# A two-layer hybrid decoder block on eight cores: rebuilding the opening, one engine for all low parts, a new job list

## The chip, the cores and the metric

The kernel runs on the 8 NeuronCores of one Trainium2 chip as one program, with other data on each core. The metric is the device time in microseconds of the slowest core.

## The reference

For 512 tokens of width 1024 (float32), two layers follow each other:

```python
cs = silu(c)
for layer in (0, 1):
    shift, scale, gate = split(cs @ ada_w[layer] + ada_b[layer], 3)
    h = rms_norm(x, ln_g[layer]) * (1 + scale) + shift
    y = even_mixer(h) if layer == 0 else odd_mixer(h)
    x = x + gate * y
```

The even mixer projects h with w_in (1024 x 3072) into aq, ak, av, az (block-sparse attention with 8 heads of 64) and bx, bz (mLSTM with 4 heads of 128 behind a causal convolution), and its output goes through w_out (1024 x 1024). The odd mixer projects into u, v, z (3072 columns), norms v, mixes it over positions in chunks of 128 with a masked 128 x 128 matrix for each of 8 groups, and computes (u * mixed * silu(z)) @ w_out.

## The kernel before

**Division.** A core owns 64 of the 512 tokens. In layer 0 a pair of cores works on the same 128 tokens and on all that come ahead of them (a window of 512 with zeros in front); in layer 1 each core takes its own 64. No core talks to another. Each core reads all weights: 32 half chunks of 1 MB (4 k-tiles of 128 rows x 512 columns, the list HALVES), and the modulation matrix: its shift and scale columns of layer 0 as `ada_first`, four quarters of 256 columns, two blocks of 1 MB each, the rest as `ada`, eight pieces of two blocks.

**Arithmetic.** A main product of layer 0 (and cv0, cv1 of layer 1) is made of three matmuls in the rounded type float32r: hi x hi, hi x lo and lo x hi. ScalarE rounds a weight block into w_hi (`split_hi`, L864 to L869), VectorE subtracts that from the block into w_lo (`split_lo`, L1155 to L1160), in two operations of 1024 columns each. Three pairs of such blocks exist (SPLIT), so w_hi of half w waits until half w - 3 is used. One half, 17, has its low part made by GpSimd (LOW_ON_POOL, L434 to L440). The last twelve halves (cu, cz, y1) are used as they are, in float32.

**Order.** `plan()` (L74 to L102) is a list of jobs written out by hand; each engine walks it and issues its own part of each job, in this order. The order in which blocks are loaded (STREAM) follows from the same list. SyncE loads them into a ring of 5 places (L346 to L367); a load waits until the block five places before it has been used: for an `ada` or `ada_first` block its sums, for a block that is split the second half of its low part. Three of the late blocks are loaded by ScalarE's queue outside the ring (`early`). PSUM banks 0 to 3 hold the main products, banks 4 to 7 go round among all smaller products.

**The opening.** x arrives transposed in two loads. `stats`: ScalarE squares it, VectorE adds pairs, TensorE sums with a matrix of ones (L480 to L486), `rstd`: 1/sqrt by Ln and Exp on ScalarE and a refinement of three operations on VectorE. `pre`, q, which: the sums of quarter q for shift (0) or scale (1); silu(c) stands in column 0 of 32 columns of c_pad, so that four tiled matmuls at a time add up into rows 0, 32, 64 and 96 of a bank (L500 to L510); ScalarE copies the bank to `ada_row` (L851 to L855). `premod` turns this into columns by matmuls against ones (L512 to L519), and VectorE makes mod (shift) and gain from it (L1113 to L1121). `xn`: x times rstd in place (L1103 to L1105). `h`: ScalarE writes h_hi = gain * xn + mod rounded (L857 to L862); VectorE computes the same exactly and subtracts h_hi (L1144 to L1153). `fold` multiplies the gate weights of the mLSTM with the block-diagonal matrices that GpSimd builds (L388 to L402). `gpart`, w, a are the main matmuls of bx with half w and k-tiles 2a and 2a + 1, 24 each; `gemm` is a whole job of 12.

**Later.** `ada`, n sums piece n (L776 to L784), `mod`, n turns a shift or scale piece of layer 1 into columns (L521 to L527). `y0a` and `y0b` are the output of layer 0; `evacuate` multiplies by the gate and adds to x in xres (L1178 to L1185), `x1` norms it, `h1t` turns it. `vnorm`, `spat`, `z1`, `z1t` are the gating unit of layer 1, `gate1` its gate.

```python
STREAM.append(("split", _job[1], 0))
...
last = STREAM[n - RAW]
...
low_ready(sp, last[1], 1)
```

## Time and profile before

| | |
|---|---|
| median of 3 runs | 246.81 us (246.59 to 246.93) |
| profiled execution | 247.85 us |
| its span, slowest core (core 3) | 246.1 us |
| spans of the cores | 238.7 to 246.1 us |
| TensorE busy | 224.0 us (91%) |
| VectorE busy | 137.1 us (56%) |
| ScalarE busy | 114.3 us (46%) |
| GpSimd busy | 32.3 us (13%) |
| read from HBM | 63.66 MB, 260 GB/s over the span |

PE is TensorE's matmuls, PEld its weight loads, DVE VectorE, ACT ScalarE, POOL GpSimd, SPq SyncE's queue. A matmul's end is modelled, so the starts of matmuls tell more than their durations. PEclk is the granted clock of TensorE as a share of full speed. The page's slices are 6.15 us each. Stated times are from the span's start on core 3, if no other core is named.

### The profile page before, as it was taken

The page shows a single profiled execution, that of the slowest core. Times are in us where ns is not written, and L with a number is a line of the kernel's source. Part 1 is how long each engine was busy: PE and PEld are TensorE (multiplying, and loading weights), DVE is VectorE, ACT ScalarE, POOL GpSimd, SP SyncE. Part 2 cuts the span into 40 slices and gives each one's busy share as a digit, 9 for nine tenths or more (in the row PEclk, how much of TensorE's full clock was granted, in tenths as well). Part 3 has the DMA queues.
Part 4 walks back from the last instruction along what each step waited for, and adds up shares of the span by engine and source line. Part 5 has one row for each costly group of instructions (what it writes and reads, how often), then busy time and mean ns, then how long its engine had stood idle before and what let it go on. Part 6 is the DMA issues. An engine that isn't in the chain of part 4 may idle for free.

```text
span 246.1 us, 3352 instructions; the slowest of 8 cores (238.7 to 246.1 us)
## 1 busy us (share of the span) xinstructions
PE 224.0 (91%) x1245; PEld 153.0 (62%) x1245; DVE 137.1 (56%) x274; ACT 114.3 (46%) x195; POOL 32.3 (13%) x62
## 2 busy tenths in 40 slices
PE   0294999999999999999999999999999789999983
PEld 0133867778885855688767679668887248733330
DVE  0347274378779904449654457768678776330302
ACT  2456050528364506566458924645646369053000
POOL 4598100010000000000000100000201600034000
PEclk9999556999988899999999999999999958888999
DMA  6999999789969918796278464596396899999931
GB/s 162 286 324 341 357 328 364 217 241 310 337 238 345 353 64 310 214 340 236 99 257 348 158 264 170 172 297 260 101 306 192 285 285 313 344 345 330 358 134 43
DMA packets 9408, 64.13 MB, mean 261 GB/s; under 512 B 1072, under 2 KB 1200, under 8 KB 1968
## 3 DMA queue, kind: packets, MB, share of 16 engines
q1 hardware_dynamic: 8064, 57.94, 69.7%
q10 hardware_dynamic: 720, 3.89, 4.8%
q0 software_dynamic: 608, 2.10, 2.8%
q8 instruction: 10, 0.16, 0.3%
q14 instruction: 6, 0.05, 0.1%
HBM read 63.66 MB, written 0.26 MB: 260 GB/s over the span
## 4 chain that ended last, share of the span: by engine, by line
PE 83%; DMA 7%; DVE 4%; issue 2%; ACT 1%; SPq 1%; DVEq 0%; ACTq 0%
PE bank L562 43%; PE bank L588 10%; DMA raw<-ada_first 7%; PE bank L782 5%; PE bank L690 3%; PE bank L508 3%; PE bank L517 2%; PE bank L735 2%; PE bank L753 2%; PE bank L672 1%; PE bank L682 1%; PE bank L525 1%; DVE at_h_hi L1185 1%; PE bank L738 1%; PE bank L763 1%
## 5 line engine op out<-in xcount | busy, mean ns | idle before, releaser
L562 PE MATMUL bank<-w_hi,h_hi 128*128 128x512 f32 x120 | 50.1, 418 | 0.0
L1084 DVE TENSOR_TENSOR w_lo<-raw,w_hi 128x1024 fp32r<-128x1024 f32 x38 | 44.7, 1220 | 9.7 <-ACT w_hi L828 9.6
L562 PE MATMUL bank<-w_hi,h_lo 128*128 128x512 f32 x120 | 48.2, 402 | 0.0
L562 PE MATMUL bank<-w_lo,h_hi 128*128 128x512 f32 x120 | 48.2, 401 | 0.0
L828 ACT ACTIVATE w_hi<-raw 128x1024 fp32r<-128x1024 f32 x40 | 40.0, 1056 | 14.7 <-PE bank L562 12.2
L562 PEld LDWEIGHTS bank<-w_hi,h_hi 128*128 128x128 f32 x120 | 23.6, 196 | 7.6 <-issue 3.0
L562 PEld LDWEIGHTS bank<-w_lo,h_hi 128*128 128x128 f32 x120 | 23.5, 196 | 5.1
L562 PEld LDWEIGHTS bank<-w_hi,h_lo 128*128 128x128 f32 x120 | 23.5, 196 | 4.4
L828 ACT ACTIVATE ada_row<-bank 128x256 f32<-128x256 f32 (+1 forms) x16 | 7.9, 498 | 24.8 <-PE bank L508 15.8
L588 PE MATMUL bank<-raw,bx_kt 128*64 128x512 f32 x72 | 17.4, 631 | 0.7 <-ACT bx_kt L828 0.7
L782 PE MATMUL bank<-raw,c_pad 128*32 128x512 f32 x128 | 16.0, 612 | 1.4 <-DMA raw<-ada 1.4
L485 PE MATMUL bank<-at_h_hi,ones 128*128 128x512 f32 x8 | 6.6, 1002 | 10.9 <-DVE at_h_hi L1094 10.9
L562 PE MATMUL bank<-h_hi,w_hi 128*128 128x512 f32 x32 | 14.0, 438 | 0.0
L562 PE MATMUL bank<-h_lo,w_hi 128*128 128x512 f32 x32 | 13.6, 426 | 0.0
L562 PE MATMUL bank<-h_hi,w_lo 128*128 128x512 f32 x32 | 13.5, 421 | 0.0
L508 PE MATMUL bank<-raw,c_pad 128*32 128x256 f32 x128 | 9.6, 445 | 3.4 <-DMA raw<-ada_first 3.4
L588 PEld LDWEIGHTS bank<-raw,bx_kt 128*64 128x64 f32 x72 | 5.8, 145 | 10.8 <-issue 9.8
L445 POOL TENSOR_SCALAR_AFFINE_SELECT wts<-wts 128x512 f32<-128x512 f32 x1 | 0.6, 634 | 83.6 <-ACT wts L950 83.6
L861 ACT ACTIVATE h_hi<-act,mod,gain 128x512 fp32r<-128x512 f32 x8 | 6.1, 808 | 11.4 <-DVE act L1105 7.0
L485 PEld LDWEIGHTS bank<-at_h_hi,ones 128*128 128x128 f32 x8 | 2.4, 318 | 14.1 <-issue 11.8
L508 PEld LDWEIGHTS bank<-raw,c_pad 128*32 128x32 f32 x128 | 4.2, 124 | 8.2 <-issue 6.9
L782 PEld LDWEIGHTS bank<-raw,c_pad 128*32 128x32 f32 x128 | 3.3, 110 | 8.6 <-issue 6.0
(246 smaller groups left out, 339.9 us busy)
## 6 DMA issues: line engine op xcount, KB each, us to landing
raw<-weights SPq DMA_DIRECT2D x29, 1024.0 KB, 8.8
raw<-ada SPq DMA_DIRECT2D x16, 1024.0 KB, 7.0
raw<-ada_first SPq DMA_DIRECT2D x8, 1024.0 KB, 13.4
act<-x_t SPq DMA_DIRECT2D x2, 1024.0 KB, 9.2
act<-weights ACTq DMA_DIRECT2D x1, 1024.0 KB, 5.6
act<-ln_gb POOLq DMA_DIRECT2D x2, 512.0 KB, 6.3
vals_probs<-weights ACTq DMA_DIRECT2D x1, 1024.0 KB, 7.0
pt_a<-weights ACTq DMA_DIRECT2D x1, 1024.0 KB, 11.7
```

The source lines that it names most:

```text
L485: last = pe.matmul(b[:, :], ones[:, :], sq[:, 2 * n, :], start=n == 0, stop=n == KT // 2 - 1)
L508: last = pe.matmul(b[32 * j:32 * j + 32, 0:QC], c_pad[:, k, :], block[:, k, :], start=k < 4, stop=k >= 4, tile_position=(0, 32 * j))
L517: last = pe.matmul(b[:, 2 * which + n:2 * which + n + 1], ada_row[:, which, P * n:P * n + P], ones[:, 0:1], start=True, stop=True)
L562: last = pe.matmul(b[:, :], lhs, rhs, start=first and i == 0 and n == 0, stop=final and i == KH - 1 and n == 2)
L588: last = pe.matmul(b[OWN_T * side:OWN_T * side + OWN_T, :], left[:, place[0], place[1]], block[:, 2 * kk + side, :], start=IS_FIRST[w] and ...
L690: last = pe.transpose(b[:, P * q:P * q + P], src(q), ident[:, :])
L735: pe.matmul(b[:, :], qt[r, h // 2, :], kt[r, h // 2, :], start=True, stop=False, tile_position=(DA * e, 0))
L753: last = pe.matmul(b[DA * e:DA * e + DA, 0:P], vatt[:, t, P * p + DA * e:P * p + DA * e + DA], pt[p][:, t, P * e:P * e + P], start=t == 0, ...
L782: last = pe.matmul(b[32 * j:32 * j + 32, :], c_pad[:, KH * kh + j, :], raw[:, s, j, :], start=kh == 0, stop=kh == 1, tile_position=(0, 32 ...
L828: return nc.scalar.activation(dst, src, ACT.Copy)
L861: nc.scalar.activation(h_hi[:, k, :], act[:, k, :], ACT.Identity, bias=mod[:, 0, k:k + 1], scale=gain[:, 0, k:k + 1]).then_inc(h_hi_ready, 1)
L1084: return v_e.tensor_tensor(dst, whole, hi.bitcast(F32), ALU.subtract)
```

## The change

- Shift and scale sums of a quarter share one bank. c_pad gets a 33rd column and silu(c) stands in column 1, so that c_at(k, row) puts it in column 0 or 1 of the 32. The job is `pre`, q with both blocks; `premod` is two matmuls against two columns of gate_sel, which add the four partial rows and keep shift and scale apart. In layer 1 the pieces 2 and 3, and 4 and 5, are paired in the same way (PAIRS), so `mod` 3 and `mod` 5 and the jobs `ada` 3 and 5 go.
- A tile of h takes three operations: VectorE computes x * gain * rstd, ScalarE adds mod and rounds, VectorE computes (x + mod) - h_hi. Before it were four.
- TensorE starts with 16 matmuls of ones with ones (WARM).
- GpSimd builds gate_sel first and makes each block-diagonal matrix of four heads in one operation; it makes no low parts, half 17 goes to VectorE.
- The job list is ordered anew (only the new one is shown; before it is `plan()` above). In the opening the order of loads becomes: both blocks of quarter 0, w 0, both of quarter 1, w 1, quarter 2, quarter 3, w 2.

```diff
...
-LOW_ON_POOL = (17,)
+WARM = 16
+PAIRS = (2, 4)
...
+    return [("warm",), ("stats",), ("pre", 0), ("premod", 0), ("fold",), ("rstd",), ("xn", 0, 2), ("h", 0, 2),
+            ("part", 0, 0), ("part", 0, 1), ("pre", 1), ("premod", 1), ("xn", 2, 4), ("h", 2, 4), ("gpart", 0, 0),
+            ("part", 1, 0), ("pre", 2), ("premod", 2), ("part", 1, 1), ("pre", 3), ("xn", 4, 6), ("gpart", 0, 1),
+            ("h", 4, 6), ("premod", 3), ("xn", 6, 8), ("h", 6, 8), ("gpart", 1, 0), ("split", 2), ("split", 3),
+            ("gpart", 1, 1), ("gemm", 2, 0), ("split", 4), ("gemm", 3, 0), ("split", 5), ("ada", 0), ("split", 6),
+            ("conv", 0), ("gemm", 4, 0), ("gemm", 5, 0), ("mv", 0), ("mv", 1), ("conv", 1), ("gemm", 6, 0),
+            ("ada", 1), ("conv", 2), ("conv", 3), ("gemm", 6, 1), ("gemm", 6, 2), ("gate", 0), ("split", 7),
+            ("xc",), ("gemm", 6, 3), ("split", 8), ("gates",), ("gemm", 7, 0), ("split", 9), ("gemm", 7, 1),
+            ("gemm", 7, 2), ("gtok",), ("mv", 2), ("lf",), ("gate", 1), ("mv", 3), ("ada", 2), ("cum",), ("mq",),
+            ("arow",), ("split", 10), ("gemm", 7, 3), ("mqk",), ("gemm", 8, 0), ("mcol",), ("split", 11),
+            ("gemm", 9, 0), ("knorm",), ("azt",), ("gemm", 10, 0), ("mod", 2), ("split", 12), ("qt",), ("bzt",),
+            ("mb",), ("gemm", 10, 1), ("kt", 0), ("mst", 0), ("gemm", 10, 2), ("kt", 1), ("kt", 2), ("kt", 3),
+            ("s", 0), ("s", 1), ("gemm", 10, 3), ("mpv", 0), ("p", 0), ("mst", 1), ("mst", 2), ("p", 1),
+            ("ptr", 0), ("s", 2), ("s", 3), ("ada", 4), ("p", 2), ("ptr", 1), ("p", 3), ("mst", 3), ("split", 13),
+            ("ptr", 2), ("s", 4), ("s", 5), ("p", 4), ("mpv", 1), ("gemm", 11, 0), ("mpv", 2), ("mpv", 3),
+            ("p", 5), ("ptr", 3), ("mnt",), ("ptr", 4), ("s", 6), ("s", 7), ("mnv",), ("mstat",), ("gemm", 11, 1),
+            ("gemm", 11, 2), ("p", 6), ("p", 7), ("ptr", 5), ("mnorm",), ("gemm", 11, 3), ("hbt",), ("early", 20),
+            ("mod", 4), ("pv", 0), ("ptr", 6), ("ptr", 7), ("y", 4, 8), ("pv", 1), ("pv", 2), ("split", 14),
+            ("pv", 3), ("y", 0, 2), ("y", 2, 4), ("early", 21), ("split", 15), ("gemm", 12, 0), ("gemm", 13, 0),
+            ("split", 16), ("split", 17), ("gemm", 14, 0), ("gemm", 15, 0), ("x1",), ("ada", 6), ("ada", 7),
+            ("h1t", 0), ("xsel",), ("h1t", 1), ("split", 18), ("gemm", 16, 0), ("plain", 22), ("split", 19),
+            ("plain", 23), ("gemm", 17, 0), ("gemm", 18, 0), ("gemm", 19, 0), ("early", 24), ("plain", 25),
+            ("vnorm",), ("plain", 26), ("gemm", 20, 0), ("gemm", 21, 0), ("gemm", 22, 0), ("gemm", 23, 0),
+            ("gemm", 24, 0), ("plain", 27), ("gemm", 25, 0), ("plain", 28), ("plain", 29), ("spat",),
+            ("gemm", 26, 0), ("plain", 30), ("gemm", 27, 0), ("z1",), ("plain", 31), ("z1t",), ("gate1",),
+            ("gemm", 28, 0), ("gemm", 29, 0), ("gemm", 30, 0), ("gemm", 31, 0)]
...
 STREAM = []
 for _job in SCHED:
     if _job[0] == "pre":
-        STREAM.append(_job)
+        STREAM += [(*_job, 0), (*_job, 1)]
     elif _job[0] == "ada":
-        STREAM += [(*_job, 0), (*_job, 1)]
+        STREAM += [("ada", _n, _kh) for _n in range(_job[1], _job[1] + 1 + (_job[1] in PAIRS)) for _kh in range(2)]
     elif _job[0] == "plain":
         STREAM.append(("plain", _job[1], 0))
-    elif _job[0] in ("split", "hi") or (_job[0] == "part" and _job[2] == 0):
+    elif _job[0] == "split" or (_job[0] == "part" and _job[2] == 0):
         STREAM.append(("split", _job[1], 0))
 PLACE = {item: n for n, item in enumerate(STREAM)}
 
...
+USED = {0: ("premod", 2), 1: ("premod", 3), 2: ("gate", 1), 4: ("gate", 0), 6: ("mod", 4), 7: ("mod", 2)}
+def row_of(n):
+    return n // 2 % 2 if n in PAIRS else n % 2
...
-        c_pad = sb("c_pad", [P, KT, 32])
+        c_pad = sb("c_pad", [P, KT, 33])
...
-            if w in LOW_ON_POOL:
-                eng.wait_ge(pool_lo_ready, 2 * LOW_ON_POOL.index(w) + part + 1)
-            else:
-                eng.wait_ge(w_lo_ready, 2 * (w - sum(p < w for p in LOW_ON_POOL)) + part + 1)
+            eng.wait_ge(w_lo_ready, 2 * w + part + 1)
+        def c_at(k, row):
+            return c_pad[:, k, 1 - row:33 - row]
...
-                        sp.wait_ge(psum_ready, READY[last])
+                        if last[2]:
+                            sp.wait_ge(psum_ready, READY[("pre", last[1])])
+                        else:
+                            sp.wait_ge(pre_block, last[1] + 1)
-                        sp.wait_ge(psum_ready, READY[last[0:2]])
+                        if last[1] in PAIRS:
+                            sp.wait_ge(ada_block, PAIRS.index(last[1]) + 1)
+                        else:
+                            sp.wait_ge(psum_ready, READY[("ada", last[1] - (last[1] - 1 in PAIRS))])
...
-                    for h in range(MH):
-                        last = pool.tensor_tensor(dst[:, m, h, :].rearrange("p (b o) -> p b o", o=4),
-                                                  small[:, m, h:h + 1, :].to_broadcast((P, 32, 4)),
-                                                  block_diag.rearrange("p (b o) -> p b o", o=4), ALU.mult)
+                    last = pool.tensor_tensor(dst[:, m, :, :].rearrange("p h (b o) -> p h b o", o=4),
+                                              small[:, m].unsqueeze(2).to_broadcast((P, MH, 32, 4)),
+                                              block_diag.rearrange("p (b o) -> p b o", o=4).unsqueeze(1).to_broadcast(
+                                                  (P, MH, 32, 4)), ALU.mult)
...
+            def warm():
+
+                b = fresh(pe, ("stats",))
+                pe.wait_ge(consts, 1)
+                for _ in range(WARM):
+                    pe.matmul(b[:, 0:P], ones[:, :], ones[:, :], start=True, stop=True)
...
-            def quarter_sums(q, which):
-
-                b = fresh(pe, ("pre", q, which))
+            def quarter_sums(q):
+
+                b = fresh(pe, ("pre", q))
                 pe.wait_ge(c_ready, 1)
-                s = landed(pe, ("pre", q, which))
-                block = raw[:, s, :, :].rearrange("p k n -> p (k n)").rearrange("p (k n) -> p k n", k=KT)
-                for k in range(KT):
-                    j = k % 4
-                    last = pe.matmul(b[32 * j:32 * j + 32, 0:QC], c_pad[:, k, :], block[:, k, :], start=k < 4,
-                                     stop=k >= 4, tile_position=(0, 32 * j))
+                for which in range(2):
+                    s = landed(pe, ("pre", q, which))
+                    block = raw[:, s, :, :].rearrange("p k n -> p (k n)").rearrange("p (k n) -> p k n", k=KT)
+                    for k in range(KT):
+                        j = k % 4
+                        last = pe.matmul(b[32 * j:32 * j + 32, 0:QC], c_at(k, which), block[:, k, :],
+                                         start=which == 0 and k < 4, stop=which == 1 and k >= 4, tile_position=(0, 32 * j))
+                    if which == 0:
+                        last.then_inc(pre_block, 1)
                 last.then_inc(psum_ready, 1)
-                for which in range(2):
-                    after_emptied(pe, ("pre", q, which))
-                    for n in range(2):
-                        last = pe.matmul(b[:, 2 * which + n:2 * which + n + 1], ada_row[:, which, P * n:P * n + P],
-                                         ones[:, 0:1], start=True, stop=True)
+                after_emptied(pe, ("pre", q))
+                pe.wait_ge(sel_ready, 1)
+                for n in range(2):
+                    last = pe.matmul(b[:, 2 * n:2 * n + 2], ada_row[:, q % 2, P * n:P * n + P], gate_sel[:, 0:2],
+                                     start=True, stop=True)
...
-            def quarter_out(q, which):
-                b = product(act_e, ("pre", q, which))
-                if q:
-                    act_e.wait_ge(psum_ready, READY[("premod", q - 1)])
-                copy(ada_row[:, which, 0:QC], b[:, 0:QC]).then_inc(emptied["act"], 1)
+            def quarter_out(q):
+                b = product(act_e, ("pre", q))
+                if q >= 2:
+                    act_e.wait_ge(psum_ready, READY[("premod", q - 2)])
+                copy(ada_row[:, q % 2, 0:QC], b[:, 0:QC]).then_inc(emptied["act"], 1)
-                act_e.wait_ge(mod_ready, k0 // 2 + 1)
-                    nc.scalar.activation(h_hi[:, k, :], act[:, k, :], ACT.Identity, bias=mod[:, 0, k:k + 1],
-                                         scale=gain[:, 0, k:k + 1]).then_inc(h_hi_ready, 1)
+                    nc.scalar.activation(h_hi[:, k, :], act[:, k, :], ACT.Identity, bias=mod[:, 0, k:k + 1]).then_inc(
+                        h_hi_ready, 1)
...
+                dve.wait_ge(mod_ready, k0 // 2 + 1)
-                    v_e.tensor_tensor(act[:, k, :], act[:, k, :], rstd, ALU.mult).then_inc(xn_ready, 1)
+                    v_e.scalar_tensor_tensor(out=act[:, k, :], in0=act[:, k, :], scalar=gain[:, 0, k:k + 1], in1=rstd,
+                                             op0=ALU.mult, op1=ALU.mult).then_inc(xn_ready, 1)
...
+            def columns_out(label, layer, k0, n):
+                b = product(dve, label)
+                two = b[:, 0:2 * n].rearrange("p (k w) -> p w k", w=2)
+                r = KT * layer + k0
+                v_e.tensor_tensor(mod[:, layer, k0:k0 + n], two[:, 0, :], col("shift_b", r, n), ALU.add)
+                g = gain[:, layer, k0:k0 + n]
+                v_e.scalar_tensor_tensor(out=g, in0=two[:, 1, :], scalar=1.0, in1=col("scale_b", r, n), op0=ALU.add,
+                                         op1=ALU.add).then_inc(emptied["dve"], 1)
+                after_emptied(dve, label)
+                v_e.tensor_tensor(g, g, col("ln_g", r, n), ALU.mult).then_inc(mod_ready, 1)
...
-                dve.wait_ge(mod_ready, k0 // 2 + 1)
-                    dve.wait_ge(xn_ready, k + 1)
-                    v_e.tensor_scalar(act[:, k, :], act[:, k, :], gain[:, 0, k:k + 1], mod[:, 0, k:k + 1], ALU.mult,
-                                      ALU.add).then_inc(h_exact, 1)
-                for k in range(k0, k1):
-                    dve.wait_ge(h_exact, k + 1)
-                    minus(h_lo[:, k, :], act[:, k, :], h_hi[:, k, :]).then_inc(h_ready, 1)
+                    v_e.scalar_tensor_tensor(out=h_lo[:, k, :], in0=act[:, k, :], scalar=mod[:, 0, k:k + 1],
+                                             in1=h_hi[:, k, :].bitcast(F32), op0=ALU.add, op1=ALU.subtract).then_inc(h_ready, 1)
...
```

## Rows read from the trace of the kernel before

**Rows 1.** Span and mean granted TensorE clock of the cores.

```profile
...
core 0: 238.7 us, clock 0.957
...
core 3: 246.1 us, clock 0.924
...
core 7: 245.5 us, clock 0.929
...
```

**Rows 2.** Page of core 3: busy tenths of TensorE and its granted clock.

```profile
...
PE   0294999999999999999999999999999789999983
...
PEclk9999556999988899999999999999999958888999
...
```

**Rows 3.** Chain of waits, core 3: start us, duration us, what.

```profile
...
3.44 18.36 DMA raw<-ada_first
...
27.60 1.70 PE bank L517 x8
...
34.66 8.46 PE bank L562 x24
...
46.10 5.59 PE bank L562 x24
...
54.67 19.84 PE bank L562 x84
...
144.11 0.79 PE bank L525 x8
...
```

**Rows 4.** Windows, core 3: length, PE, PEld, DVE, ACT, POOL busy, clock, DMA share, GB/s.

```profile
...
20.00:44.00 24.00, 22.07 (x132) 16.99 (x136) 13.54 (x26) 6.09 (x10) 4.74 (x12) 0.64 0.99 346
...
0.00:44.00 44.00, 29.67 (x156) 19.81 (x160) 18.36 (x33) 14.54 (x23) 18.05 (x49) 0.81 0.94 308
...
70.00:86.00 16.00, 16.00 (x74) 11.77 (x73) 15.01 (x24) 9.17 (x13) 0.00 (x0) 0.83 0.88 303
60.00:180.00 120.00, 120.00 (x693) 89.24 (x692) 78.87 (x170) 65.01 (x120) 2.92 (x5) 0.98 0.69 240
...
```

**Rows 5.** Timeline of TensorE, last column matmuls of the opening: core 0, then core 7.

```profile
49.88 1.18 PE L517 MATMUL bank<-ones,ada_row 128*128 128x1 f32 x8
...
55.38 1.18 PE L517 MATMUL bank<-ones,ada_row 128*128 128x1 f32 x8
```

**Rows 6.** Tile act, core 3, first 60 us: duration ns min/median/max, first and last start.

```profile
...
L1105 DVE TENSOR_TENSOR act<-act,pt_a x8: 680/683/685, 29.7 to 52.8; 128x512 f32<-128x512 f32 x8
L861 ACT ACTIVATE h_hi<-act,mod,gain x8: 798/808/817, 30.5 to 55.9; 128x512 fp32r<-128x512 f32 x8
L1149 DVE TENSOR_SCALAR act<-act,gain,mod x8: 546/547/548, 31.4 to 56.8; 128x512 f32<-128x512 f32 x8
L1084 DVE TENSOR_TENSOR h_lo<-act,h_hi x8: 682/684/685, 32.5 to 57.9; 128x512 fp32r<-128x512 f32 x8
...
```

**Rows 7.** Timeline of core 3, opening.

```profile
...
13.15 5.88 POOL L399 TENSOR_TENSOR wbd_q<-cols,num 128x128 f32<-128x128 f32 x12
...
21.89 0.69 DVE L1080 SCALAR_TENSOR_TENSOR pt_a<-pt_a 128x512 f32<-128x512 f32 x1
...
21.93 1.07 PE L508 MATMUL bank<-raw,c_pad 128*32 128x256 f32 x16 [3.41 <-DMA raw<-ada_first]
...
```

**Rows 8.** Timeline of core 3, SyncE's DMA issues.

```profile
...
24.97 0.44 SPq L367 DMA_DIRECT2D raw<-weights  x1
...
```

**Rows 9.** Page groups: low parts on VectorE.

```profile
...
L1084 DVE TENSOR_TENSOR w_lo<-raw,w_hi 128x1024 fp32r<-128x1024 f32 x38 | 44.7, 1220 | 9.7 <-ACT w_hi L828 9.6
...
```

**Rows 10.** Groups by line, core 3, 190 to 204 us: xcount, busy us, mean ns, idle.

```profile
...
L439 POOL TENSOR_TENSOR w_lo<-raw,w_hi 128x1024 fp32r<-128x1024 f32 x2 | 5.2, 2594 | 12.3 <-ACT w_hi L828 12.3
L1185 DVE TENSOR_TENSOR at_h_hi<-at_h_hi,at_h_lo 128x512 f32<-128x512 f32 x2 | 4.8, 2420 | 0.1
...
```

**Rows 11.** Timeline of core 3, around the turned mLSTM output.

```profile
...
170.11 1.11 DVE L1309 TENSOR_SCALAR num<-num,mv,gt 128x128 f32<-128x128 f32 x4
...
173.49 0.60 PE L690 MATMUL bank<-ident,num 128*128 128x128 f32 x4
...
```

106 lines of the change are left out of this document (31 added, 75 removed).

## The prediction, made before the changed kernel was run

> **What bounds the kernel now.** I read the spans of all cores first, because the time is that of the slowest. The profiled execution took 247.85 us, 1.75 us more than the 246.1 us span of its slowest core and 1.04 us more than the 246.81 us median. The cores differ by 7.4 us, and the slow ones have the lower granted clock [rows 1]. Then the page: TensorE is nearly full from the fifth slice to the 31st, and its clock stands at half from about 25 to 37 us [rows 2], that is 1.2 instead of 2.4 GHz. So the kernel is an opening that fills TensorE late, a long full stretch, the gap of the first residual near 190 us, and layer 1. Between 60 and 180 us TensorE of core 3 is busy for 120.00 of 120 us [rows 4]; no other engine can shorten that part, only less work on TensorE or a higher clock.
>
> The chain of waits tells what the opening is made of [rows 3]: the transfer of the second block of ada_first up to 21.8 us, the sums, the fold, the columns of quarter 0 (27.60), then the first main matmuls (34.66), the later quarters between them, and the long run that begins with half 1 of bx at 54.67 us. The first 24 main matmuls took 8.46 us at half clock and the next 24 took 5.59 us at full clock. The same point, the end of the last column matmuls, is 51.06 us on core 0 and 56.56 us on core 7 [rows 5].
>
> **The transfers.** From 20 to 44 us the DMA engines are at 0.99 share and 346 GB/s, and by 44 us 308 GB/s x 44 us = 13.6 MB have come [rows 4]. That is x and the columns (2.3 MB), eight blocks of ada_first and two of weights (1.05 MB each) and the gate rows (0.8 MB), 13.6 MB in sum. So the last block of ada_first lands at about 44 us before, and one block costs 3.0 us. All these bytes stay. The change cannot bring quarter 3 earlier than 44 us; what it can do is to have less left on TensorE behind it.
>
> **The opening after the change, step by step.** (1) The first block of weights gives its place to the second ada_first block, which so lands one block earlier, 21.8 - 3.0 = 18.8 us. (2) The sums take 1.07 us [rows 7], the copy about 0.4, two column matmuls instead of four half of 1.70, then the fold. Before, fold and columns fill 23.0 to 29.3 us, nearly all at half clock [rows 2, 3, 7]. If the denser work from 17 us keeps the clock up, the fold ends near 23.7, else near 26.2 us. The 16 warming matmuls are over before x has landed and cost no path time; their other bound is nothing gained, as TensorE then idles again. (3) VectorE now copies the fold before it refines rstd, three operations of 0.69 us [rows 7], so rstd comes at 26.1 (28.6) us where it was 23.3. This chain is new on the path. (4) A tile of h goes from 0.683 + 0.547 + 0.684 = 1.91 us of VectorE [rows 6] to two operations with a scalar and two tensors. Their nearest row is L1080, 0.69 us [rows 7]: 1.38 us, 0.53 us less per tile and 4.3 us over eight. None of it is TensorE's; it makes the low parts come earlier and counts as cover, zero by itself. ScalarE's step stays at 0.81 us. (5) The first main matmuls can start near 31.8 us (34.3), against 34.66. At full clock they end at 37.3, at half clock at 40.3 (42.8). (6) SyncE's sixth block no longer waits for ada_first's third place but for the first low parts of w 0, now behind the first two tiles of h, about 32 (34.5) us. In the old order the matching wait ended at 24.97 [rows 8]. The wait stands ahead of the three last ada_first blocks in SyncE's queue; the block issued before it and the gate rows keep the DMA busy until about 34. So I let quarter 3 land at 44 to 46 us. (7) Quarter 2 and the first sums of quarter 3 fit in between. Behind the last block stand half of the sums (0.95), 24 main matmuls (5.5), two column matmuls (0.55): half 1 of bx starts at 44 + 7 = 51 us at best. I take **51.5 us** instead of 54.67, a gain of 3.2 us on core 3, about 5 on core 7 and none on core 0. Its bounds are 51.0 and 53.5 us.
>
> GpSimd makes the block-diagonal matrices in 5 operations of 4 x 128 columns instead of 20; the last twelve of these took 5.88 us, 0.49 each [rows 7]. Between 4 x 0.49 and less for each, they are ready no later than before, and the fold wants them only at 21 us: zero. gate_sel moves into the time in which GpSimd waits for the columns: zero.
>
> **The middle.** The order is new nearly everywhere, the work isn't. On TensorE two jobs of column matmuls of layer 1 go. One lies in the full stretch, 0.79 us [rows 3]; the other lay in the gap near 193 us and is free. Of the sums nothing goes, they are only paired. I looked for waits that could arise: at the turned mLSTM output the norm ended at 171.22 us before and TensorE came at 173.49 [rows 11], 2.3 us of slack. Now the last two scores (1.6 us by my estimate, less 0.5 for a turned block that comes in) lie ahead of the values instead of behind them, and a copy of probabilities (0.7) and one normalizing (0.65) stand ahead of the norm on VectorE: 1.1 + 0.7 + 0.65 is 2.45, a wait of about 0.2 us. The third early load is issued behind gemm 19, some 6 us later; its use comes some 8 us behind that, the ring is then full and idle, and one block costs 3.0 us: zero, or up to 3 us should other blocks crowd it.
>
> **The first residual.** GpSimd's two low-part operations took 2.59 us each, and beside them the two additions on VectorE took 2.42 us each instead of about the 0.69 us of this shape [rows 10, 7]. After, VectorE does these low parts itself, 2 x 1.22 us [rows 9], and both additions fall back: 2 x (2.42 - 0.69) = 3.46 us saved, 2.44 added, and about 0.3 us of waiting for ScalarE's second half. I take 0.7 us of gain. The bounds are 0 and 3.4, the last if the low parts hid wholly.
>
> **Sum.** 3.2 + 0.8 + 0.7 - 0.2 = 4.5 us. The profiled execution would become 247.85 - 4.5 = 243.35 us, the median 246.81 - 4.5 = **242.3 us**.
>
> **Rivals.**
> A. The clock falls all the same and the opening stays slow (fold and first matmuls at half clock, the last block at 46 us, start of the long run at 53.5 to 54). For it: the gaps while TensorE waits for quarter 1 and for the columns remain, and cores of one execution differed here by 5.5 us [rows 5]. Against it: the last block bounds the end, so half clock before 40 us is mostly hidden. Gain 1.0 + 1.3 = 2.3 us, 244.5 us.
> B. The granted clock. Core 3 ran at 0.83 from 70 to 86 us, and at 0.98 over 60 to 180 [rows 4]. If all eight cores now reach the full stretch together and two more such stretches appear, they cost 2 x 16 x 0.17 = 5.4 us: 247.7 us, no gain. The Trainium skill (TensorE: Matmul & The Clock Gate, Part 1) says that a die goes to 13/16 of the clock once a third core on it runs dense matmuls. The trace agrees with the level, 0.81 and 0.83, and not with the extent, as core 3 had it for only some 16 of these 120 us. By that rule alone all 120 us would stand at 0.81, 20 us or more above my forecast; the sum does not use it.
> C. Slower: the new order makes TensorE wait in the full stretch. The place is the attention part, 140 to 176 us, where VectorE has the maxima, the normalizing, the copies of probabilities and the low parts of w 13 in a new sequence before s 4. A wait of 3.41 us in the opening was followed by some 16 us at half clock [rows 2, 7]. A like one here costs 3.4 us and half of 8 us or more, 7.4 us together: 242.3 + 7.4 = 249.7 us. It decides from 4.5 us of new waits on. Against it: the work between dependent jobs is about as long as before at each place I followed, and VectorE is busy for 79 of 120 us [rows 4].
> D. More is won: quarter 3 lands at 43, the clock stays up, and the additions gain their full 3.4 us: 51 us and 3.4 - 0.7 more, 239.5 us.
>
> **Chances.** Forecast (240.8 to 243.8) 0.52, A 0.22, B 0.10, C 0.10, D 0.06. This measurement can tell 0.2%, 0.5 us, from no change. Faster takes the forecast, A, D and a little of B: 0.82. Within 0.2%: 0.06, the middle of B. Slower: C and the rest of B, 0.12. The range 239.8 to 247.0 leaves out C, a part of B and the end of D.
>
> **What would show it.** Step 1: the sums of quarter 0 end near 20 us. Steps 5 and 7: main matmuls from 32 us, the long run from 51 to 52 us, all cores within 2 us of each other there. Middle: TensorE still busy for 120 of 120 us between 60 and 180. First residual: both additions near 0.7 us. The prediction is wrong if the long run starts after 53.5 us, if the DMA shows a hole near 32 us of more than 2 us, if waits stand on TensorE between 60 and 185 us, or if the 0.81 stretches grow.

## The result, and the profile of the changed kernel

The changed kernel takes 250.58 us (median) where the kernel before takes 246.79 us on the same chip. The ratio is 1.0116, with a 95% interval of 1.0076 to 1.0156: it is slower, by 2.9 us in the middle of the interval. (Ratios leave disturbed executions out, medians don't, so one isn't the quotient of the others, here and below.) The profiled execution took 251.0 us. Its slowest core is core 2 with a span of 249.2 us; the lines below answer to [rows 1].

```profile
...
core 0: 244.5 us, clock 0.905
...
core 2: 249.2 us, clock 0.900
...
core 7: 246.7 us, clock 0.916
...
```

The slices of the page, core 2, answer to [rows 2]:

```profile
...
PE   8298599999999999999999999999999399999763
...
PEclk9977558999988999988999999999998669889998
DMA  6999999299998997649994108991999999639961
GB/s 164 280 341 328 352 341 323 99 283 322 343 351 259 314 331 274 221 162 272 320 355 164 39 0 234 288 321 66 248 311 326 327 352 341 218 134 277 309 259 42
```

TensorE is as full as before from the sixth slice to the 31st. The gap at the first residual is deeper (a 3 in the 32nd slice, where before has a 7), and the clock has two 6s there, where before has a 9 and a 5. In DMA and GB/s there are holes: the eighth slice (99 GB/s, 44 to 50 us), the 23rd and 24th (39 and 0), the 28th (66, 168 to 174 us, just ahead of early 20), and the 35th and 36th (218 and 134 GB/s) in layer 1. The kernel before has holes too, but at other places, and none from the 32nd to the 38th slice (285 GB/s and more):

```profile
...
GB/s 162 286 324 341 357 328 364 217 241 310 337 238 345 353 64 310 214 340 236 99 257 348 158 264 170 172 297 260 101 306 192 285 285 313 344 345 330 358 134 43
```

The chain of waits of core 2 answers to [rows 3] (start us, duration us, what):

```profile
...
4.93 24.95 DMA raw<-ada_first
...
33.39 8.46 PE bank L583 x24
...
46.94 5.69 PE bank L583 x24
...
52.97 16.53 PE bank L583 x72
...
188.16 10.20 DMA raw<-ada
198.40 1.93 PE bank L805 x8
...
203.87 11.76 PE bank L583 x48
...
230.44 12.47 DMA raw<-weights
...
```

Two long DMA pieces stand late in it. TensorE is held until 198.40 us by the last block of the last ada product. At the end it is held by the last block of weights, landed at 242.91 us (230.44 + 12.47); the end comes 6.3 us behind.

Five stages make the span of a core: the opening up to the first matmul of bx half 1 behind the last columns; the full stretch to the last matmul of y0; the first residual to the first matmul of v; v and u up to the transposes of z1; and the tail. I read their limits from the timeline of TensorE and took each length on each core. Lowest to highest (mean), us:

```
                     opening      full stretch   residual    v and u      tail
before, first chip   50.5-56.4    133.9-136.4    10.0-11.5   30.2-32.1    12.0
                     (53.7)       (135.2)        (10.7)      (31.0)       (12.0)
after, first chip    52.7-54.1    133.3-137.2    9.9-13.7    29.7-30.4    12.4-15.3
                     (53.4)       (135.1)        (12.5)      (30.2)       (13.5)
```

On the slowest cores, 3 before and 2 after, that is 54.5 to 52.8, 136.0 to 137.2, 11.5 to 13.6, 32.1 to 30.3 and 12.0 to 15.3 us: -1.7 + 1.2 + 2.1 - 1.8 + 3.3 = 3.1 us, the growth of the span. The 1.2 us are mostly granted clock. Core 3 of before had one stretch of some 16 us at 0.83 [rows 4]; core 2 now has two, which costs 16 x 0.17 = 2.7 us more. From that goes what the new list gained, some 1.8 us by the second set below (windows of core 2; columns as in [rows 4]):

```profile
...
20.00:44.00 24.00, 19.59 (x120) 13.88 (x120) 12.22 (x21) 7.69 (x12) 1.50 (x3) 0.64 1.00 338
...
60.00:180.00 120.00, 119.66 (x704) 88.53 (x703) 77.46 (x172) 62.84 (x118) 2.93 (x5) 0.95 0.76 242
70.00:86.00 16.00, 16.00 (x83) 10.73 (x76) 13.82 (x20) 7.55 (x11) 0.00 (x0) 0.84 0.94 302
102.00:118.00 16.00, 16.00 (x97) 10.79 (x96) 8.11 (x29) 6.83 (x12) 0.00 (x0) 0.83 0.65 199
...
```

The last columns of the opening end at 53.16 us on core 0 and at 54.27 us on core 7, where [rows 5] has 51.06 and 56.56 us:

```profile
52.66 0.50 PE L538 MATMUL bank<-gate_sel,ada_row 128*128 128x2 f32 x4
...
53.77 0.50 PE L538 MATMUL bank<-gate_sel,ada_row 128*128 128x2 f32 x4
```

The opening of core 2 in the timeline, against [rows 7, 8], and the operations of a tile of h, against [rows 6]:

```profile
...
18.82 1.07 PE L527 MATMUL bank<-raw,c_pad 128*32 128x256 f32 x16 [0.30 <-DMA raw<-ada_first]
...
19.95 14.27 SPq L383 DMA_DIRECT2D raw<-ada_first  x4
...
24.84 0.22 DVE L1136 COPY num<-bank 128x64 f32<-128x64 f32 x1 [3.38 <-PE bank L514]
...
29.93 1.93 PE L527 MATMUL bank<-raw,c_pad 128*32 128x256 f32 x16 [2.20 <-DMA raw<-ada_first]
...
33.25 0.77 PE L583 MATMUL bank<-h_hi,w_hi 128*128 128x512 f32 x1
...
```

```profile
...
L1130 DVE SCALAR_TENSOR_TENSOR act<-act,gain,pt_a x8: 743/746/752, 27.1 to 54.1; 128x512 f32<-128x512 f32 x8
L886 ACT ACTIVATE h_hi<-act,mod x8: 715/722/725, 27.9 to 54.9; 128x512 fp32r<-128x512 f32 x8
L1166 DVE SCALAR_TENSOR_TENSOR h_lo<-act,mod,h_hi x8: 744/752/1125, 28.7 to 55.7; 128x512 fp32r<-128x512 f32 x8
...
```

At the first residual (groups by line, 184 to 204 us, core 2), against [rows 10], the additions have fallen from 2.42 to 0.69 us:

```profile
...
L1199 DVE TENSOR_TENSOR at_h_hi<-at_h_hi,at_h_lo 128x512 f32<-128x512 f32 x2 | 1.4, 692 | 0.1
...
```

The early loads were issued at 153.84 us (the first) before, and now at 172.75 and 180.82 us (timelines of ScalarE's queue, before and then after):

```profile
153.84 0.34 ACTq L1024 DMA_DIRECT2D act<-weights  x1
```

```profile
...
172.75 0.36 ACTq L1048 DMA_DIRECT2D act<-weights  x1
180.82 0.33 ACTq L1048 DMA_DIRECT2D vals_probs<-weights  x1
```

### The profile page after: what moved, and what is told of

The parts are those of the page before. It is cut to its first block, busy times and chain, and to the rows that moved or that the text cites. A ratio compares the mean times of both kernels' runs of the same rounds, so it can differ in the third digit from the quotient of the medians.

```text
span 249.2 us, 3298 instructions; the slowest of 8 cores (239.6 to 249.2 us)
## 1 busy us (share of the span) xinstructions
PE 225.6 (91%) x1245; PEld 151.4 (61%) x1245; DVE 134.6 (54%) x268; ACT 110.2 (44%) x189; POOL 24.1 (10%) x45
## 4 chain that ended last, share of the span: by engine, by line
PE 74%; DMA 19%; DVE 3%; SPq 2%; issue 1%; ACT 1%; DVEq 0%; ACTq 0%
PE bank L583 41%; DMA raw<-ada_first 10%; PE bank L609 6%; PE bank L805 6%; DMA raw<-weights 5%; DMA raw<-ada 4%; PE bank L711 3%; PE bank L527 2%; PE bank L756 2%; PE bank L774 2%; PE bank L693 1%; PE bank L703 1%; SPq L383 1%; DVE w_lo L1108 1%; PE bank L622 1%; PE bank L759 1%
## 5 line engine op out<-in xcount | busy, mean ns | idle before, releaser
L1108 DVE TENSOR_TENSOR w_lo<-raw,w_hi 128x1024 fp32r<-128x1024 f32 x40 | 47.1, 1220 | 11.0 <-ACT w_hi L854 11.0
L805 PE MATMUL bank<-raw,c_pad 128*32 128x512 f32 x128 | 18.1, 694 | 4.3 <-DMA raw<-ada 4.3
L609 PE MATMUL bank<-raw,bx_kt 128*64 128x512 f32 x72 | 17.6, 619 | 2.2 <-DMA raw<-weights 2.2
L854 ACT ACTIVATE ada_row<-bank 128x512 f32<-128x512 f32 (+1 forms) x10 | 5.1, 511 | 25.8 <-PE bank L527 13.2
L583 PE MATMUL bank<-h_lo,w_hi 128*128 128x512 f32 x32 | 13.6, 426 | 0.0
L609 PEld LDWEIGHTS bank<-raw,bx_kt 128*64 128x64 f32 x72 | 5.3, 141 | 13.2 <-issue 12.7
L527 PE MATMUL bank<-raw,c_pad 128*32 128x256 f32 x128 | 10.1, 446 | 3.5 <-DMA raw<-ada_first 3.5
L886 ACT ACTIVATE h_hi<-act,mod 128x512 fp32r<-128x512 f32 x8 | 5.5, 722 | 14.4 <-DVE act L1130 14.4
L503 PE MATMUL bank<-at_h_hi,ones 128*128 128x512 f32 x8 | 5.8, 834 | 4.9 <-DVE at_h_hi L1118 4.7
L1010 ACT ACTIVATE act<-bank,mx,qs 128x512 f32<-128x512 f32 x8 | 6.2, 778 | 7.3 <-DVE mx L1354 7.3
L1353 DVE TENSOR_REDUCE mx<-bank 128x1 f32<-128x512 f32 x8 | 5.5, 687 | 5.8 <-PE bank L759 5.8
## 6 DMA issues: line engine op xcount, KB each, us to landing
raw<-ada_first SPq DMA_DIRECT2D x8, 1024.0 KB, 15.3
vals_probs<-weights ACTq DMA_DIRECT2D x1, 1024.0 KB, 11.5
```

What stands on the lines that cost most here:

```text
L503: last = pe.matmul(b[:, :], ones[:, :], sq[:, 2 * n, :], start=n == 0, stop=n == KT // 2 - 1)
L527: last = pe.matmul(b[32 * j:32 * j + 32, 0:QC], c_at(k, which), block[:, k, :], start=which == 0 and k < 4, stop=which == 1 and k >= 4, ti ...
L583: last = pe.matmul(b[:, :], lhs, rhs, start=first and i == 0 and n == 0, stop=final and i == KH - 1 and n == 2)
L609: last = pe.matmul(b[OWN_T * side:OWN_T * side + OWN_T, :], left[:, place[0], place[1]], block[:, 2 * kk + side, :], start=IS_FIRST[w] and ...
L805: last = pe.matmul(b[32 * j:32 * j + 32, :], c_at(KH * kh + j, row), raw[:, s, j, :], start=row == 0 and kh == 0, stop=row == rows - 1 and ...
L854: return nc.scalar.activation(dst, src, ACT.Copy)
```

## The experiments

Every kernel ran beside the kernel before on the same chip, and the ratio is to that one. Each set had a chip of its own, and on these four the kernel before took 244.2 to 244.8 us (median), 2 to 2.6 us less than on the chip of the result. So times in us that an expectation gives are compared by the ratio. The stages of all kernels stand in a table behind the last one. They come from one traced execution each, and the kernel before was traced only on the chip of the second set (x6_before): stages of the other sets are held against it across chips.

**First set: the moved loads, the ring and the list.** x1_loads puts the three early loads back:

```diff
+("split", 13), ("early", 20), ("ptr", 2), ("s", 4)
-("hbt",), ("early", 20),
-("y", 2, 4), ("early", 21), ("split", 15)
+("gemm", 14, 0), ("early", 21), ("gemm", 15, 0)
+("gemm", 17, 0), ("early", 24), ("gemm", 18, 0)
-("gemm", 19, 0), ("early", 24)
```

> The changed kernel with only the three loads outside the ring put back where they stood before the change: early 20 behind mst 3, early 21 behind gemm 14, early 24 behind gemm 17. Theory L (the transfers of the new list collide): with early 20 and 21 away from the stretch 172 to 198 us, the second block of ada 7 lands about 3 us earlier than its 197 to 198 us, the stretch from the last matmul of y0 to the first of cv0 falls from 12.2-13.7 to 11-12 us, and the median is 1 to 2 us under that of the changed kernel. Theory C (the granted clock alone costs the time): these stretches stay as long as they are, within 0.5 us, and the median too.

Measured: 249.43 us, ratio 1.0189 (1.0143 to 1.0235). The first residual fell to 9.6 to 12.0 us, but v and u rose to as much as 35.8 us, and the whole is not under the changed kernel's 1.0116, where I had expected 1 to 2 us less. Alone, this repair shows no gain of the whole.

x2_ring alone restores the order of two blocks in SyncE's ring:

```diff
-("split", 18), ("gemm", 16, 0), ("plain", 22), ("split", 19), ("plain", 23)
+("split", 18), ("split", 19), ("gemm", 16, 0), ("plain", 22), ("plain", 23)
```

> The changed kernel with split 19 ahead of plain 22 again, as before the change. Theory R (the ring): block 27 no longer waits for the use of block 22, lands some 5 us earlier than its 220 to 229 us, all later blocks follow one another, and the stretch from the turned z1 to the end is 12.0 us on all cores, where it was up to 15.3: 1 to 3 us off the slowest core. Theory C: the tail stays at 12.4 to 15.3 us, since the clock sets it.

Measured: 246.97 us, ratio 1.0099 (1.0063 to 1.0135). The tail fell to 12.4 us on every core; the residual stayed at 13.2 to 14.5 us. The theory of the ring is right on the tail, but the interval still meets that of the changed kernel, so that this repair alone gains 1 to 3 us isn't shown. x3_both makes both edits:

> Both edits together. If the transfers are what the new list loses by, the two gains add: 247 us or below, no slower than the kernel before. If the granted clock is what it loses by: 249 to 250 us as the changed kernel.

Measured: 244.10 us, ratio 0.9989 (0.9958 to 1.002). Both together give back the whole loss: each alone leaves a kernel that is slower than before. Next, x4_oldrest keeps the new opening and takes the list of before from the first whole job on:

> The new opening and all rebuilt operations, but the old list from the first whole job on (without the jobs that the pairing removes; the paired pieces 2 and 3 are summed behind split 10, half 17 is split on VectorE). If the new list as a whole is what costs, this is 245 to 246.5 us: the opening costs nothing or gains up to 1 us, the missing column matmuls gain 0.8. If the opening is what costs (cold clock of 10.2 us on all cores), it is 248 us or more.

Measured: 247.28 us, ratio 1.0119 (1.0086 to 1.0151). I had expected 0.3 to 1.8 us under the kernel before, and it is 2.9 us over it, which is where the rival theory (the opening is what costs) had put it. Yet the opening stage is no longer than in the others, 54.2 us. The loss lies in the full stretch, 134.7 to 138.5 us: on every core TensorE waits 1.9 us there for ScalarE (1.39 for num and 0.53 for pt_a), and on four cores 1.3 to 3.3 us for blocks of ada as well. So the old list and the new opening don't fit each other.

**Second set: the clock, the opening.** x5_after is the changed kernel unaltered on another chip, x6_before a trace of the kernel before on that chip.

> The changed kernel once more, unaltered, so that it stands beside its variants on one chip. On the runs of the variants on the second chip the stretch from half 1 of bx to the last matmul of y0 was 131.9 us, where the first chip showed 133.3 to 137.2 with the granted clock at 0.81 in parts. Theory L+R (transfers): it is 1.0 to 1.3% over the kernel before here too, with a first residual of 13 to 14 us and a tail of 13 to 15. Theory C (granted clock): without 0.81 stretches it comes down to the kernel before, ratio 1.000 or under.

> The kernel before, unaltered, for a trace on the same chip. If the clock had hidden a gain of the new order, half 1 of bx to the last matmul of y0 takes 133.9 us here as on the undisturbed cores of the first trace, against 131.9 us for the new list; its opening would show half 1 of bx at 50.5 to 56.5 us, different from core to core.

Measured: 247.39 us, ratio 1.0176 (1.0127 to 1.0225), and 245.3 us for the traced execution of before. On this chip neither kernel lost any clock in the full stretch, and the loss is as large. By stages (means) it is 0.6 us of opening, -1.8 of full stretch, 3.5 of residual, -0.3 of v and u, 1.5 of tail: 3.5 us. So the clock of the full stretch is not the cause. The chain of waits shows both places, first x5_after, core 4, then x3_both, core 0:

```profile
...
184.50 11.22 DMA raw<-ada
...
195.77 1.94 PE bank L805 x8
...
225.87 13.26 DMA raw<-weights
...
```

```profile
...
184.81 7.87 DMA raw<-ada
...
192.72 1.94 PE bank L805 x8
...
222.76 11.26 DMA raw<-weights
...
```

Issued at nearly the same time, the last block of ada lands 3.0 us earlier with both repairs (192.68 against 195.72). The last block of weights is issued 3.1 us earlier and lands 5.1 us earlier.

x7_open is x3_both with the main matmuls of quarter 0 ahead of quarter 1's sums:

```diff
-("h", 0, 2), ("part", 0, 0), ("part", 0, 1), ("pre", 1), ("premod", 1), ("xn", 2, 4), ("h", 2, 4), ("gpart", 0, 0),
+("part", 0, 0), ("xn", 0, 2), ("h", 0, 2), ("fold",), ("part", 0, 1), ("gpart", 0, 0), ("pre", 1), ("premod", 1),
```

> x3_both with another opening list: rstd is refined before the fold is copied, the first low parts of w 0 come ahead of xn, the first 24 main matmuls come ahead of the sums of quarter 1, and the sums of quarter 3 behind gpart 0 1. Theory O (the opening loses because TensorE idles from 27 to 33 us and SyncE waits for the low parts of w 0): the first main matmul moves from 33-37 to 28-30 us, half 1 of bx from 53-55 to 50-52 us, and the median falls by 1 to 2.5 us against x3_both where the tail lets it through. Theory T (the transfers bound the whole now): half 1 of bx comes earlier, but the end doesn't move by more than 0.5 us, since the last block lands when it did.

Measured: 246.1 us, ratio 1.0114 (1.0062 to 1.0166). The main matmuls did begin at 26.5 to 28.9 us, but the opening ended at 52.0 to 57.2 us, no earlier. So its end is not set by its begin; it follows the last blocks of ada_first and what stands behind them. That the whole is 1.2% slower than before, where x3_both is equal, neither theory had: the slowest core is the one whose opening ended at 57.2 us. x8_warm0 is x3_both with WARM = 0:

> x3_both without the 16 warming matmuls. If they help, the time at half clock before half 1 of bx grows and the median rises by 1 us or more. If they do nothing on the path, all stays within 0.3%; the stats then run at half clock (the first sums end 0.5 to 1 us later), which the transfer of the second block of quarter 0 hides.

Measured: 244.84 us, ratio 1.0017 (0.9988 to 1.0046). From 14 to 50 us the clock was 0.76 to 0.81 on the eight cores without the warming matmuls and 0.73 to 0.76 with them (x3_both). No gain of theirs shows.

**Third set: the same causes, one at a time, in the kernel before.** x9_bloads moves only the three early loads, to where the change has them; x10_blow makes only the low parts of half 17 on VectorE (`LOW_ON_POOL = ()`, ("split", 17) for "hi" and "lo"); x11_oldopen joins the code and opening of before with the repaired list.

```diff
-("mst", 3), ("early", 20),
+("gemm", 11, 3), ("hbt",), ("early", 20),
+("pv", 3), ("early", 21), ("split", 15)
-("gemm", 14, 0), ("early", 21)
-("gemm", 17, 0), ("early", 24)
+("gemm", 19, 0), ("early", 24)
```

> The kernel before, with only the three early loads issued where the changed kernel issues them (20 behind the turned mLSTM output, 21 ahead of split 15, 24 behind gemm 19). Theory (the transfers of early 20 and 21 crowd those of ada 6 and 7, so the turned h1 waits for ada 7's second block): from the last matmul of y0 to the first of layer 1's v 12.5 to 15 us instead of 10.3 to 11.5, the whole 1.5 to 3.5 us slower. Rival (the residual is lost to the new list and the paired sums, not to these transfers): that stage stays at 10.3 to 11.5 us and the whole within 0.5 us of the kernel before.

Measured: 248.1 us, ratio 1.014 (1.0109 to 1.0172). The residual took 12.4 to 14.2 us. Three jobs moved in the old list make a loss of the size of the whole change's. It lies elsewhere in part: against x6_before the residual is 2.1 us longer and v and u 3.2 us, and the tail is 1.5 us shorter. The chain of core 3 of x9_bloads, and behind it that of core 3 of x6_before, where no DMA piece stands before the residual ends (TensorE is released by VectorE):

```profile
...
184.30 10.91 DMA raw<-ada
195.25 1.93 PE bank L782 x8
...
```

```profile
...
189.84 0.73 ACT pt_a L878 x2
...
192.93 0.99 PE bank L763 x4
...
219.99 11.58 DMA raw<-weights
231.70 1.95 PE bank L588 x8
...
```

> The kernel before, with only the low parts of half 17 made on VectorE as one split, none on GpSimd. The step of my prediction: both additions of the first residual fall from 2.42 to about 0.7 us, two operations of 1.22 us come in, the whole 0.7 us faster (bounds 0 and 3.4). Rival (the turned h1 waits for a transfer, not for VectorE): the additions fall but the stage keeps its length, 10.3 to 11.5 us, and the whole stays within 0.3 us.

Measured: 244.73 us, ratio 1.0002 (0.9973 to 1.003). The residual did shorten, from 10.3 to 11.4 us to 9.6 to 9.8 us, and the whole did not. The gain is returned at the end. The slowest cores, both core 4: x6_before, then x10_blow:

```profile
...
226.20 11.40 DMA raw<-weights
237.74 1.95 PE bank L588 x8
...
```

```profile
...
223.96 13.29 DMA raw<-weights
237.39 1.95 PE bank L588 x8
...
```

SyncE issues the last block 2.2 us earlier (223.96 against 226.20) and it takes 1.9 us longer to land, as other blocks are ahead of it. (The two traces are from two chips.)

> The kernel before with its own opening, sums and tiles of h; from the first main matmuls of half 2 on the changed kernel's list with early 20, 21 and 24 back at their old places and split 19 ahead of plain 22, the sums of layer 1 still with a job of columns each, low parts of half 17 on VectorE. Theory (the new opening gives the slowest cores nothing, the new list's middle gives 1 to 2 us): half 1 of bx starts at 51 to 57 us as before, the long stretch is 132 to 133 us instead of 133.9, the time 0.5 to 1.5 us under the kernel before, the same as the changed kernel with both repairs or up to 1 us better. Rival (the gain of the middle came from the dropped column job and the new opening alone): the long stretch stays at 133.9 us and the time within 0.3 us of the kernel before.

Measured: 246.81 us, ratio 1.0101 (1.0066 to 1.0136). The full stretch took 134.4 to 138.1 us where I had expected 132 to 133: my theory missed here. One part I had counted wrong. This kernel has two jobs of column matmuls more in that stretch than x3_both, worth 1.8 us by the timeline of TensorE. Waits of 0.5 us and half clock on four cores, 1.7 us and more, make the rest.

**Fourth set: which early load, and what bounds the end.** x12_e21 is x3_both with early 21 left where the change put it; x13_low21 is x10_blow with early 21 moved there; x14_less24 is x10_blow with only a quarter of the third early load, so that it leaves out a part of layer 1:

```diff
-act_e.dma_start(early[n], weights[w].rearrange("p (k n) -> p k n", k=KH)).then_inc(early_in[n], 16)
+ks = slice(0, 1 if w == 24 else KH)
+act_e.dma_start(early[n][:, ks, :], weights[w].rearrange("p (k n) -> p k n", k=KH)[:, ks, :]).then_inc(early_in[n], 16)
```

> The changed kernel with early 20 and 24 at their old places and split 19 ahead of plain 22, early 21 left where the change put it, ahead of split 15. Theory one (early 20 is the costly one of the two: it gives up an idle stretch at 153 us; early 21 alone fits between the blocks near 180 us and takes 3 us off the transfers at the end): the first residual stays at 10.5 to 12 us, the last stage shrinks from 14.1 to 15.5 to 12 to 13.5 us, the time 1 to 2 us under the kernel before. Theory two (early 21 collides with the blocks of ada 6 and 7): the first residual 12.5 to 14 us, the time 1 to 2 us over it.

> The kernel before with the low parts of half 17 on VectorE and early 21 issued ahead of split 15. The same two theories in the old list. One: the first residual stays near 9.6 us, the last block of weights lands 2 to 3 us earlier, the time 1 to 2.5 us under the kernel before. Two: the first residual grows to 11.5 to 13 us, the time is the same or up to 2 us over it.

> The kernel before with the low parts of half 17 on VectorE and three quarters of the third early load (half 24) not transferred: the products of half 24 use what lies in that tile, so part of layer 1 is left out. Theory (the end is bound by the landing of the last block of weights, the transfers behind the first residual being back to back): that block lands about 2.2 us earlier and the time falls by 1.5 to 2.3 us. Rival (TensorE or the copies bound the end): nothing over 0.3 us.

Measured: 243.98 us, ratio 0.9973 (0.9932 to 1.0015); 243.58 us, ratio 0.9972 (0.9924 to 1.0021); and 243.65 us, ratio 0.9958 (0.9915 to 1.0001). Against its parent early 21 costs the residual 1.6 us (x12_e21) or 1.0 us (x13_low21), and gives 3.3 us back in v, u and the tail. So the stages go theory one's way, with a residual that grows more than it said. The 1 to 2.5 us off the whole that it gave are not shown: both ratios are 0.3% under 1, some 0.7 us. x2_ring and x12_e21 differ in early 20 and 24. The residual is 1.2 us longer in x2_ring, which only early 20 can do, as 24 is issued behind it; v and u are 2.2 us longer, and between 20 and 24 that stays undivided. x14_less24 lies 0.4%, about 1 us, under x10_blow, with intervals that overlap; from the last matmul of y0 to the end it takes 52.2 us where x10_blow takes 53.3 (means of the table). That is between the 1.5 to 2.3 us of the theory and the nothing of the rival and excludes neither: that the transfers bound the end in part is likely, not shown.

```
mean us (lowest to highest of the eight cores)
              opening            full stretch          residual          v and u           tail
x6_before     53.9 (51.2-56.7)   133.9 (133.9-133.9)   11.0 (10.3-11.4)  28.3 (27.8-29.7)  13.5 (13.0-14.2)
x5_after      54.5 (53.1-55.9)   132.1 (131.9-132.6)   14.5 (13.7-15.5)  28.0 (27.7-28.2)  15.0 (13.9-16.2)
x1_loads      54.5 (53.4-56.1)   131.9 (131.9-132.2)   10.9 (9.6-12.0)   32.3 (29.9-35.8)  14.8 (13.6-15.5)
x2_ring       54.6 (53.7-56.3)   132.4 (131.9-133.5)   13.7 (13.2-14.5)  30.0 (28.9-32.1)  12.4 (12.4-12.4)
x3_both       53.9 (52.8-55.3)   132.1 (131.9-132.4)   10.9 (9.6-12.1)   28.8 (27.8-29.9)  14.7 (14.1-15.5)
x4_oldrest    54.2 (53.3-55.3)   136.0 (134.7-138.5)   10.1 (9.6-10.8)   28.9 (27.7-30.1)  14.1 (13.6-14.7)
x7_open       54.9 (52.0-57.2)   132.3 (131.9-133.5)   10.9 (10.4-11.8)  28.2 (27.7-29.7)  14.3 (13.5-14.8)
x8_warm0      54.9 (53.8-58.6)   132.1 (131.9-132.4)   10.6 (9.6-12.1)   28.9 (27.7-29.8)  14.3 (13.6-14.6)
x9_bloads     52.7 (51.1-54.4)   133.7 (133.7-133.8)   13.1 (12.4-14.2)  31.5 (29.9-33.0)  12.0 (12.0-12.0)
x10_blow      52.7 (51.4-55.4)   133.9 (133.9-133.9)   9.6 (9.6-9.8)     29.2 (27.8-29.8)  14.5 (14.0-14.9)
x11_oldopen   53.3 (51.7-55.0)   135.6 (134.4-138.1)   10.4 (9.6-11.7)   28.8 (27.8-30.1)  14.6 (13.9-16.6)
x12_e21       54.4 (53.4-55.7)   132.1 (131.9-132.4)   12.5 (10.2-14.4)  27.8 (27.7-28.0)  12.4 (12.4-12.7)
x13_low21     53.0 (50.9-55.9)   134.2 (134.2-134.3)   10.6 (9.8-11.8)   27.8 (27.7-28.0)  12.6 (12.0-13.9)
x14_less24    52.7 (51.1-54.3)   133.9 (133.9-134.0)   9.8 (9.6-10.2)    28.7 (28.2-29.9)  13.7 (12.0-14.7)
```

x13_low21 and x12_e21 have the lowest ratios with the whole computation, some 0.3% under the kernel before; their intervals hold 1, so that they beat it isn't shown. Against the changed kernel both are clearly faster.

The table also tells how the two repairs go together. From the last matmul of y0 to the end, residual, v and u, and tail add up to 52.8 us in x6_before, 57.5 in x5_after, 58.0 with the loads put back alone (x1_loads), 56.1 with the ring put back alone (x2_ring), and 54.4 with both. So the two losses don't add, and x3_both is still 1.6 us longer there than the kernel before. By these means it equals that kernel because the new list's full stretch is 1.8 us shorter.

## Why the prediction was wrong

The forecast was 242.3 us, and the range ended at 247.0 us; the profiled execution missed the sum of 243.35 us by 251.0 - 243.35 = 7.7 us. The step that failed is the pricing of the moved transfers: the third early load was put at zero, and the moves of the first and second, and of one block in the ring, had no term at all. The runs show what they cost. Put back together (x3_both) they give 3.1 us behind the full stretch, and the ratio goes from 1.0116 and 1.0176 (two chips) to 0.9989. The term of the opening was too large as well, 3.2 us where 1.7 came.

- **Steps 1 to 3, the first sums and the fold.** Quarter 0's sums began at 18.82 us, as forecast (18.8). The clock fell to half within the fold, whose copy started at 24.84 us, between the 23.7 and the 26.2.
- **Step 4, a tile of h.** 0.746 + 0.752 = 1.50 us of VectorE instead of 1.38; ScalarE's step fell to 0.72 us, which I had left at 0.81. None of it was on the path.
- **Step 5, the first main matmul.** It came at 33.25 us, within 31.8 to 34.3, but not by the sum that I had made for it: the list puts quarter 1's sums ahead of it, and those waited for a block until 29.93 us. The first 24 took 8.46 us at half clock, to the hundredth what they took before. The clock did not stay up.
- **Steps 6 and 7, quarter 3 and the end of the opening.** Four issues of SyncE span 19.95 to 34.22 us, so the wait for the low parts of w 0 is there. (It is the eighth block that waits for them, not the sixth.) The last block of ada_first landed at 45.8 us, in my 44 to 46, but I had taken 44 + 7 for the end. With 45.8 + 7.1 it is 52.9, in the bounds 51.0 to 53.5; on cores 4, 5 and 7 it is 53.6 to 54.1, past them. The term of 3.2 us was 1.7 us on the slowest cores. On the second chip it was 0.8 us (56.7 to 55.9), with a mean that rose by 0.6. On the first chip the opening became nearly equal on all cores, slower on the fast ones. The traces show two things that go with it. From 14 to 50 us the mean clock is 0.74 to 0.78 on all cores, where three cores of before had 0.86; and the DMA delivers less, 295 GB/s on core 2 against 320 on core 3 of before (before, then after). The second is no cause of the late end. It is mostly the hole of the eighth slice, which lies behind the last block of ada_first; up to 44 us both have the same, 305 and 308 GB/s.

```profile
...
14.00:50.00 36.00, 32.59 (x191) 23.34 (x191) 17.89 (x37) 13.12 (x20) 10.30 (x28) 0.76 0.96 320
...
```

```profile
...
14.00:50.00 36.00, 30.72 (x208) 19.47 (x207) 19.26 (x32) 12.63 (x19) 6.96 (x15) 0.74 0.88 295
...
```

- **The middle.** I had given 0.8 us for one job of columns and -0.2 for the wait at the turned mLSTM output. That wait was there (some 0.3 us), and still the stretch is 1.8 to 2.0 us shorter where no clock is lost: by the timeline of TensorE about 0.8 us is the job, and the rest are small waits beside the gate rows, scores and maxima that the new order removed. Rival C's place, the attention part, held no wait worth its price.
- **The first residual.** The two additions fell to 0.69 us, as forecast, and x10_blow shows 1.4 us of gain when nothing else moves, twice my 0.7 and within 0 to 3.4. In the changed kernel it doesn't appear. Early 20 and 21, issued at 172.75 and 180.82 us, share the DMA with the blocks of ada 6 and 7, and TensorE waits for these. The Trainium skill (DMA: Bandwidth & Descriptors, Queues, rings and completion order) says that each DMA engine takes turns between the queues that it has work for, a packet at a time; by that a block on ScalarE's queue slows one on SyncE's even if it was issued behind it. The chains agree as far as they go: 11.22 us from issue to landing in x5_after, 7.87 in x3_both. The stage is 3.5 us longer on the second chip and 1.8 us (means) on the first. x9_bloads shows the three moved loads alone, 1.4% in the kernel before. Of the clock, core 2 has 0.83 from 186 to 190 us, while TensorE is still full, 0.81 in the gap, and 0.52 from 196 to 203 us. Core 3 of before had 0.55 from 197 to 204 us, so the half clock behind the gap is not new (after, then before):

```profile
...
186.00:190.00 4.00, 4.00 (x17) 3.34 (x16) 3.52 (x4) 2.62 (x3) 0.00 (x0) 0.83 1.04 348
190.00:196.00 6.00, 3.55 (x26) 0.56 (x25) 4.50 (x11) 2.60 (x7) 0.00 (x0) 0.81 0.98 330
196.00:203.00 7.00, 5.10 (x20) 1.22 (x16) 2.19 (x6) 2.33 (x5) 0.00 (x0) 0.52 0.97 332
...
```

```profile
...
197.00:204.00 7.00, 5.87 (x21) 3.35 (x18) 4.54 (x14) 4.60 (x10) 0.00 (x0) 0.55 1.02 284
...
```

- **The tail.** It was not in the sum. With plain 22 ahead of split 19, the ring place of a later block comes free only when gemm 22 has used its data. On core 2 SyncE so waits 12.2 us at a stretch for the paired matmuls (L609) and issues no load from 209.9 to 222.1 us, and the DMA idles meanwhile: 134 GB/s in the 36th slice. The waits of SyncE from 205 to 225 us (us in total, times, longest):

```profile
...
SPq L383 <- PE bank L609: 13.5, 2, 12.2
...
```

Put back alone (x2_ring) the order takes the tail to 12.4 us. Put back beside the loads (x3_both against x1_loads) it takes the ratio from 1.0189 to 0.9989. The length of the tail alone doesn't measure this, as x3_both still has 14.7 us of it: what the ring gives there, it gives in v and u.

- **Rival B, the granted clock.** The Trainium skill (TensorE: Matmul & The Clock Gate, Part 1) has a whole die drop to 13/16 once a third core on it works densely. The trace of core 2 has 0.83 from 102 to 118 us, and the other cores of its die 0.82 to 0.84 in the same window, while the four of the other die have 0.96. So this stretch is the die's, as the page says, but it ends again while TensorE stays as full. The stretch from 70 to 86 us is not the die's: cores 2 and 3 have 0.84 in it, and cores 0 and 1 of the same die 1.00. Core 3 of before had one stretch [rows 4], core 2 has both, 16 x 0.17 = 2.7 us more. So B came true in part on the first chip. It isn't what makes the kernel slower: on the second chip neither kernel had such a stretch between 60 and 180 us, and the loss was as large.
- **Rival D's sum.** Its terms give 242.3 - 0.5 - 2.7 = 239.1 us, not 239.5.

What stays open: how the 2.9 us of the first chip divide between clock and transfers, how v and u's 2.2 us divide between early 20 and 24, whether x14_less24 gained anything for its 2.2 us of bytes, why x7_open lost 1.2%, and what made the old list wait with the new opening (x4_oldrest) and the new one with the old (x11_oldopen). The order of the loads in the ring ties opening and list together, but no run isolates that.

## What to carry to other kernels

When a list is reordered, price the transfers first: for each one that moves, read from the trace which other transfers now lie beside it, who waits for those, and which idle stretch of the DMA it has left. Then look at what bounds the end. If it is the landing of the last block, what is won in an earlier stage can come back as a longer tail, as the 1.4 us of x10_blow did. Look then for bytes that can move earlier into idle DMA time. The second early load here gave 3.3 us behind the residual for 1.0 to 1.6 us in it, though a gain of the whole (0.3%) isn't shown. Restore moved parts in pairs as well as alone, as two losses can hide each other: either repair alone left 1.0099 and 1.0189, both together 0.9989.
